# Weight units fetched as 256 rows of 4 KB from two planes instead of 128 rows of 8 KB

**Profile.** One profiled execution on the slowest core, in us unless ns is written; L12 is line 12 of the kernel. 1 busy time (PEld: TensorE's weight loads), 2 busy tenths in 40 slices (PEclk: granted clock), 3 DMA queues, 4 the chain that ended last, 5 costly groups with the idle time before them and its releaser, 6 DMA issues.

```text
span 890.6 us, 12614 instructions; the slowest of 8 cores (885.0 to 890.6 us)
## 1 busy us (share of the span) xinstructions
PE 803.4 (90%) x5232; PEld 492.1 (55%) x5232; DVE 382.0 (43%) x716; ACT 256.6 (29%) x383; POOL 146.9 (16%) x278
## 2 busy tenths in 40 slices
PE   2699899898999788899999989999999999998875
PEld 1257564574444363577674456855777557764321
DVE  1833221342788652565553225423247342653201
ACT  3432120012112020463444342422265132641000
POOL 3274500219679001000000100000000010000000
PEclk9799999999999999999999989999999999999899
DMA  9999999999999999999999999988999999999995
GB/s 278 333 339 338 341 334 335 339 340 332 325 336 346 337 337 333 340 341 320 342 340 342 327 339 319 339 263 278 317 324 337 342 281 324 327 337 338 315 336 198
DMA packets 41671, 289.20 MB, mean 325 GB/s; under 512 B 4912, under 2 KB 5232, under 8 KB 7568
## 3 DMA queue, kind: packets, MB, share of 16 engines
q1 hardware_dynamic: 38736, 278.45, 93.8%
q0 software_dynamic: 2592, 9.71, 3.3%
q10 hardware_dynamic: 288, 0.26, 0.1%
HBM read 285.41 MB, written 2.98 MB: 324 GB/s over the span
## 4 chain that ended last, share of the span: by engine, by line
PE 64%; DMA 31%; ACT 2%; issue 1%; DVE 1%; SPq 0%; DVEq 0%; ACTq 0%
PE ps L1528 61%; DMA raw<-in_w 31%; ACT w_hi L790 1%; PE ps L1831 1%; PE ps L1730 1%; DVE raw_lo L1075 1%; PE ps L1646 0%; PE ps L1834 0%; ACT a_lamT L790 0%; SPq L609 0%; ACT gates L790 0%; ACT L790 0%; ACT L1003 0%; PE ps L1716 0%; PE ps L1711 0%
## 5 line engine op out<-in xcount | busy, mean ns | idle before, releaser
L1528 PE MATMUL ps<-raw,h_own 128*64 128x512 f32 (+1 forms) x1152 | 265.3, 602 | 14.8 <-DMA raw<-in_w 9.4
L1528 PE MATMUL ps<-h_hi,w_hi 128*128 128x260 f32 x704 | 179.4, 293 | 17.3 <-ACT w_hi L790 17.3
L1075 DVE TENSOR_TENSOR raw_lo<-raw,w_hi 128x1024 fp32r<-128x1024 f32 x88 | 108.0, 1269 | 200.7 <-ACT w_hi L790 200.5
L1528 PE MATMUL ps<-h_lo,w_hi 128*128 128x260 f32 x704 | 175.1, 288 | 0.0
L1528 PEld LDWEIGHTS ps<-raw,h_own 128*64 128x64 f32 x1152 | 77.7, 139 | 154.4 <-issue 127.9
L1528 PEld LDWEIGHTS ps<-h_hi,w_hi 128*128 128x128 f32 x704 | 135.9, 193 | 46.2 <-issue 46.1
L1528 PEld LDWEIGHTS ps<-h_lo,w_hi 128*128 128x128 f32 x704 | 136.1, 193 | 0.0
L790 ACT ACTIVATE w_hi<-raw 128x1024 fp32r<-128x1024 f32 x88 | 87.9, 1049 | 119.5 <-DMA raw<-in_w 119.4
L1528 PE MATMUL ps<-h_hi,raw_lo 128*128 128x260 f32 x704 | 91.6, 282 | 0.7 <-DVE raw_lo L1075 0.7
L1528 PEld LDWEIGHTS ps<-h_hi,raw_lo 128*128 128x128 f32 x704 | 87.4, 188 | 0.9 <-DVE raw_lo L1075 0.9
L1528 PE MATMUL ps<-raw,shelf 128*64 128x512 f32 x256 | 59.2, 599 | 1.5 <-issue 1.5
(11 more groups left out here) (333 smaller groups left out, 834.3 us busy)
## 6 DMA issues: line engine op xcount, KB each, us to landing
raw<-in_w SPq DMA_DIRECT2D x260, 1024.0 KB, 16.4
late<-in_x SPq DMA_DIRECT2D x4, 520.0 KB, 8.1
mem<-in_mem POOLq DMA_DIRECT2D x2, 1024.0 KB, 18.6
raw<-in_kc SPq DMA_DIRECT2D x1, 1024.0 KB, 23.3
raw<-in_vc SPq DMA_DIRECT2D x1, 1024.0 KB, 19.2
raw<-in_eks SPq DMA_DIRECT2D x1, 1024.0 KB, 22.7
a_lam<-in_d_w POOLq DMA_DIRECT2D x1, 1024.0 KB, 11.2
gates<-in_a_c POOLq DMA_DIRECT2D x1, 512.0 KB, 10.2
```

What stands on the lines that cost most here:

```text
L1075: return dve.tensor_tensor(out, a, b, ALU.subtract)
L1528: return pe.matmul(out, a, b, start=start, stop=stop)
```

**Timings so far.**

| | us |
|---|---|
| median of 3 runs | 904.69 |
| lowest and highest | 898.99, 904.85 |
| the profiled execution: span of the slowest core | 890.6 |
| spans of the 8 cores in it | 885.0 to 890.6 |
| TensorE (PE) busy, share of the span | 803.4, 90% |
| weight load (PEld) busy | 492.1, 55% |
| VectorE (DVE) busy | 382.0, 43% |
| ScalarE (ACT) busy | 256.6, 29% |
| chain of work that ended last: PE / DMA | 64% / 31% |
| median from issue to landing of a 1 MB weight unit | 16.4 |

**Task.**

```python
h = rmsnorm(x, norm_pre[l])
p = split_cols(h @ w_in[l])
...
branches = jnp.stack([oa * silu(p["a_g"]), ob * silu(p["b_g"]), oc * silu(p["c_g"]),
                      od * silu(p["d_g"]), oe * silu(p["e_g"])], axis=2).astype(x.dtype)
pb = jnp.einsum("ntcw,cwd->ntcd", branches, w_branch[l])
gate = jax.nn.sigmoid(h @ w_merge[l]).reshape(n, t, N_BRANCH, D_MODEL)
merged = jnp.einsum("ntcd,ntcd->ntd", gate, pb)
x = x + rmsnorm(merged @ w_out[l], norm_post[l])
```

**Change tried.** The host lays each unit out as two planes: the first 4 KB of all 128 rows, then the second 4 KB of all 128 rows. The DMA of a unit takes its source as 128 partitions x 2 planes x 1024 float32, and writes the same bytes to the same places of `raw`. Three units of other inputs (`eks`, `kc`, `vc`) keep their rows of 8 KB.

```diff
             for u, (kind, name, part, parts) in enumerate(STREAM):
                 if u >= SLOTS:
                     sp.wait_ge(units_done, u - SLOTS + 1)
-                sp.dma_start(raw[:, u % SLOTS], t[kind] if kind in ("eks", "kc", "vc") else t["w"][u]).then_inc(landed[u % SLOTS], 16)
+                if kind in ("eks", "kc", "vc"):
+                    sp.dma_start(raw[:, u % SLOTS], t[kind]).then_inc(landed[u % SLOTS], 16)
+                else:
+                    sp.dma_start(raw[:, u % SLOTS].rearrange("p (h c) -> p h c", h=2), t["w"][u].rearrange("h p c -> p h c")).then_inc(landed[u % SLOTS], 16)
...
-        "w": np.stack([units[name][part] for _, name, part, _ in STREAM]),
+        "w": np.stack([units[name][part].reshape(P, 2, UNIT // 2).swapaxes(0, 1) for _, name, part, _ in STREAM]),
```

**Outcome.** Slower: a run takes 1.3% more time than it did.

| | before | after |
|---|---|---|
| median time, us | 904.77 (4 runs) | 913.39 (4 runs, 912.49 to 916.30) |
| ratio, 95% interval | | 1.013 (1.009 to 1.017) |
| profiled execution: span of the slowest core, us | 890.6 | 914.5 |
| TensorE busy, us | 803.4 | 805.2 |
| weight unit, issue to landing, median us | 16.4 | 18.3 |

The kernel became 1.3% slower. TensorE did the same work in the same time; the rest of the span grew. The same bytes went in more packets.

The account below looks back on a forecast made before the run. The prediction took saturated DMA, held by memory all eight cores share, and TensorE as bounds in turn. With bytes unchanged and packet cost hidden, its terms summed to zero, giving 906 us, range 890 to 930 us.

Parts of the forecast that it names:

- DMA and TensorE take turns as the bound: Whole span: DMA engines full at 334 and 338 GB/s where weights are used fast; TensorE-bound stretches from 560 us on.
- only the DMA-bound stretches can feel the change: Stretches where all sixteen DMA engines are busy without a gap: the change can act only there, somewhat over 500 us.
- A fixed cost per packet is hidden at this load: Weight and software queues: 345 ns for 7.2 KB, 181 ns for 3.7 KB, so extra packets cost nothing beside their bytes.
- The engines go faster with rows of about 4 KB: First 16 us, rows of x: slices reach 416 and 424 GB/s, so shared memory seems to hold the steady 337.
- the sum is zero: Weight stream: the bytes stay the same, so nothing is removed and nothing added on the path.
- The strongest way to the other side: Saturated 530 us: two places 512 KB apart and some 12 ns per packet, 3% slower, 16 us more, about 921 us.
- The likeliest case: Whole kernel: time within 1% of before, chance 0.45.
- a case that had 0.30: Whole kernel: slower by over 1%, chance 0.30.

**Why the prediction missed the loss, and what made the kernel slower.**

The main cause: every DMA packet costs its engine some 9 ns beside its bytes (the median packets of 8, 4 and 2 KB took 309, 159 and 84 ns), that time is not hidden where the engines are saturated, and the change doubled the weight packets. With 4 KB packets from places 12 KB apart, so that the packets were more and the distance small, the kernel took 1.011 times as long (1.006 to 1.016), the loss of the change itself (1.013, 1.009 to 1.017). With 2 KB packets, three times as many added, it took 1.036 (1.028 to 1.045). On cores that were granted the full clock, 0.96 or more, the two added 9.4 and 36.5 us to 884.9. The change cost 8.6 us by the medians, 904.77 to 913.39, and 9.3 us on another chip at the full clock (885.5 to 894.8).

- *DMA and TensorE take turns as the bound, and only the DMA-bound stretches can feel the change.* Right. In them the engines stayed full and the rate fell (core 0, 60 to 100 us: 341 to 325 GB/s); from 560 to 640 us TensorE was busy 80.00 of 80 us both times. An estimate from 9 ns for each of 33,280 added packets over 16 engines is 18.7 us of engine time, of which 9.4 us came through. With 2 KB packets it is 56 us, of which 36.5 came through: the DMA share from 560 to 640 us, 0.92 to 0.94 with 8 and 4 KB packets, was 1.00 there, so little slack was left.
- *A fixed cost per packet is hidden at this load, since the two queues move the same 20.8 and 20.7 GB/s an engine.* This is the step that failed: the cost put at nothing measured 9 ns. The comparison put the average packet of 7.2 KB on one queue beside that of 3.7 KB on another, at other moments of the run, and both averages hold 4-byte packets (4,304 of the 38,736 on the weight queue). A cost of 9 ns is 5% of the smaller packet's 181 ns, but waiting for memory varies more than that: the usual 8 KB packet took 309 ns and a tenth of them over 610. The medians would have shown it. In the trace of before, 4 KB packets of the software queue had a median of 159 ns, and two of them are 318 ns, 9 more than the 309 of one packet of 8 KB.
- *The engines go faster with rows of about 4 KB, as slices of 416 and 424 GB/s at the start show, so the memory that all cores share sets the 337 GB/s, and the sum is zero.* Neither the reading nor the conclusion holds. A slice of 0.4 us is too short to read a rate from. The same slices from 100 to 116 us, where nearly all bytes come in packets of 8 KB, reach 471 GB/s while the mean is 338 (core 0 of before):

```profile
GB/s 348 389 358 410 307 287 410 287 246 287 287 348 410 287 328 348 307 328 389 328 348 348 348 410 348 471 246 307 307 287 328 451 328 307 348 369 328 328 348 266
```

If the memory alone had set the rate, it would have been the same for every packet size; it was 340, 334 and 320 GB/s with 8, 4 and 2 KB in the same stretch, the engines full in all of them. What the mean packet took above the usual one, the stalls, was 74 to 76 ns for each 8 KB with all three sizes. The usual packets give the rate of an engine that isn't held up, as an estimate: 8,192 B in 309 ns times 16 is 424 GB/s. The 340 is that time and the stalls added up, so packet time and stalls both count. The Trainium skill (HBM Reference, Specifications) gives about 358 GB/s as a core's share when both cores of a memory stream; the 320 to 341 GB/s here stay below it, and how the stalls arise no run here shows.
- *The strongest way to the other side: a cost of some 12 ns per packet and a row read from two places make the saturated stretches 3% slower, 16 us.* Its first half is what happened, with the cost put too high: 9 ns by the median packets, between 2 and 10 by rates and mean packet times, according to which executions are compared. Between the first two traces the rate fell by some 3%, but beside 338 to 340 GB/s with 8 KB packets, 4 KB packets moved 330 to 334 in the later ones, some 2%; of the 530 us that is 10 us, near the 8.6 to 9.4 measured. The second half, the distance, did nothing that was seen: with the halves 512 KB and 12 KB apart four cores at the full clock agreed within 0.2 us.
- *906 us, 890 to 930.* 913.39 lies inside the range, which was wide enough for the loss that the sum left out. The likeliest case, with 0.45, was a time within 1% of before; the kernel went 1.3% slower, a case that had 0.30.

The Trainium skill (DMA: Bandwidth & Descriptors, Bandwidth, Measured) puts the floor of its smallest transfer, 4 KB in 64 packets, at about 10.5 ns a packet. That is a whole transfer's time divided by its packets, not the time of one engine, so it lies near the 9 ns without confirming them. The same page (Latency and other measured facts) has copies between HBM tensors at 207 GB/s with a row pitch of 512 KiB and at 103 with 4 MiB, where 4 KiB of padding brought 214. Here 4 KB of padding between the planes changed nothing (1.012 with, 1.016 without, intervals overlapping). The two halves of a row are not such a series of rows.

What stays open: SyncE's DMA instructions now block, up to 14 us each, as the queue takes fewer units. With 8 KB packets and the queue held to four earlier units the ratio was 1.004 (0.999 to 1.009) at an unchanged rate of 339 and 340 GB/s, and cores at the full clock took 884.5 us, where the kernel before took 884.9. So a queue that short costs nothing that was seen with 8 KB packets. With 2 KB packets it was shorter still, which was not tried with 8 KB packets; there only the full engines speak against it. And in its first runs the change took 14 us more than on another chip at the full clock (909.0 against 894.8), which no run explains.

**What to carry to other kernels.**

Where all DMA engines are busy without a gap, count packets as well as bytes. By the figures of this kernel, added packets x 9 ns / 16 is an estimate of the engine time added, and the part of it that falls in DMA-bound stretches is lost. Here a rate below the engines' own best didn't mean that time on the engine was hidden; compare the median times of packets of two sizes, not the averages of two queues, and take no rate from slices of a few packets. Cutting 8 KB rows into 4 KB ones cost 1.1 to 1.6% here, into 2 KB ones 3.6%. Before two traces are subtracted, see that each is near the median of its runs: 23.9 us between two spans stood for 9 us of loss.

**What the runs showed of the hardware.**

- A packet's usual time on its engine was 309 ns for 8 KB, 159 for 4 KB and 84 for 2 KB: some 75 ns for each 2 KB and 9 ns for the packet. A 4-byte packet took 9 ns as well; the weight queue has 16 of them for each of SyncE's 269 DMAs, so they seem to tell of the landing.
- A SyncE DMA instruction of 256 rows took 368 ns against 328 for 128 rows, and many blocked, for up to 14.2 us, when the queue held some four or five earlier units of 256 rows. With 512 rows a unit it took 2.6 us in the median. While these blocked, the DMA share of core 5 stayed at 0.99 to 1.01 in the stretches read from 30 to 500 us.
- Halves of a row 12, 512 or 516 KB apart in memory made no difference that could be seen with 4 KB packets.
